# Bias rows as one product, weight tiles placed in turns, and early work reordered in a two-layer block with an expert stage

**Trace summary.** The page is one execution under the profiler, slowest core; times in us unless marked ns, Lnnn a source line. Parts: engine busy times, 40 slices in busy tenths (PEclk is TensorE's granted clock), DMA queues, the critical chain, the costliest instruction groups (busy, mean ns, idle before and its releaser), DMA issues.

```text
span 2038.3 us, 26505 instructions
## 1 busy us (share of the span) xinstructions
PE 1965.7 (96%) x10834; PEld 1056.4 (52%) x10834; DVE 747.8 (37%) x2087; ACT 425.6 (21%) x1083; POOL 100.1 (5%) x84
## 2 busy tenths in 40 slices
PE   8999999999999999999999999999999999899997
PEld 7754567885865566885463333333333333333334
DVE  4569675212768677212143222211222122112213
ACT  2161465211042465211121000000000000000003
POOL 0021220000022121000000000000000000000000
PEclk9999999999999999999999999999999999999999
DMA  7633212343543312345859999999999999999992
GB/s 252 244 138 125 84 43 84 124 165 124 207 165 124 114 53 71 116 146 194 301 203 384 427 428 428 430 429 428 429 431 428 431 428 432 431 427 427 427 421 94
DMA packets 98820, 552.29 MB, mean 271 GB/s; under 512 B 8686, under 2 KB 13202, under 8 KB 77715
## 3 DMA queue, kind: packets, MB, share of 16 engines
q1 hardware_dynamic: 98706, 550.66, 67.1%
HBM read 547.43 MB, written 3.21 MB: 270 GB/s over the span
## 4 chain that ended last, share of the span: by engine, by line
PE 81%; DMA 16%; DVE 2%; ACT 1%; issue 1%; SPq 0%; DVEq 0%; ACTq 0%
PE bank L647 28%; DMA region<-w_gate_up_dram 15%; PE bank L1232 14%; PE bank L1264 8%; PE bank L770 6%; PE bank L1006 3%; PE bank L991 3%; PE bank L1175 2%; PE bank L1161 2%; PE bank L1090 1%; PE bank L1219 1%; DMA region<-w_in_dram 1%; PE bank L850 1%; PE bank L907 1%; PE bank L874 1%
## 5 line engine op out<-in xcount | busy, mean ns | idle before, releaser
L647 PE MATMUL bank<-region 128*128 128x256 f32 (+2 forms) x2352 | 607.6, 419 | 8.2 <-DMA region<-w_in_dram 4.4
L647 PEld LDWEIGHTS bank<-region 128*128 128x128 f32 x2352 | 442.1, 191 | 162.5 <-issue 110.3
L1232 PE MATMUL bank<-region 128*64 128x512 f32 x1872 | 415.0, 597 | 24.0 <-DMA region<-w_gate_up_dram 23.2
L1232 PEld LDWEIGHTS bank<-region 128*64 128x64 f32 x1872 | 130.8, 137 | 304.0 <-issue 262.3
L2339 DVE TENSOR_SCALAR region<-bank 128x512 f32<-128x512 f32 x32 | 22.1, 691 | 681.0 <-PE bank L1232 681.0
L1264 PE MATMUL bank<-region 128*64 128x512 f32 x944 | 209.9, 595 | 9.5 <-issue 8.0
L1264 PEld LDWEIGHTS bank<-region 128*64 128x64 f32 x944 | 77.1, 137 | 122.8 <-issue 122.8
L770 PE MATMUL bank<-region 128*128 128x512 f32 x256 | 129.2, 607 | 0.0
L1674 ACT ACTIVATE region<-region 128x512 f32<-128x512 f32 x32 | 20.2, 630 | 512.4 <-DVE region L2339 512.4
L1678 ACT ACTIVATE region<-bank 128x512 f32<-128x512 f32 x32 | 19.1, 597 | 326.8 <-PE bank L1264 326.8
L1835 DVE SCALAR_TENSOR_TENSOR region<-region,layer_mem 128x256 f32<-128x256 f32 x192 | 78.0, 477 | 0.0
(11 more groups left out here) (347 smaller groups left out, 1942.8 us busy)
## 6 DMA issues: line engine op xcount, KB each, us to landing
region<-w_gate_up_dram SPq DMA_DIRECT2D x32, 4096.0 KB, 39.0
region<-w_down_dram SPq DMA_DIRECT2D x59, 2048.0 KB, 34.3
region<-w_gate_up_dram SPq DMA_DIRECT2D x53, 2048.0 KB, 21.3
region<-w_in_dram SPq DMA_DIRECT2D x44, 2048.0 KB, 8.0
layer_mem<-w_gate_up_dram SPq DMA_DIRECT2D x11, 2048.0 KB, 35.1
region<-w_out_dram SPq DMA_DIRECT2D x6, 2048.0 KB, 8.4
layer_mem<-w_down_dram SPq DMA_DIRECT2D x5, 2048.0 KB, 36.1
region<-rows_scratch SPq DMA_DIRECT2D x4, 2048.0 KB, 9.3
```

Source lines behind the costliest of these rows:

```text
L647: mm = pe.matmul(dst, lhs(k), w(k), start=(k == 0), stop=(k == n_k - 1))
L1232: mm = pe.matmul(pb[g][hf * 64:(hf + 1) * 64, :], XT[:, 2 * (j % 2) + kk, j // 2, :], wj[:, kk, c:c + NB], start=(first and j == 0 and kk ...
```

**Old kernel.**

| What | Value |
|---|---|
| Median of 3 runs | 2038.42 us (2038.29 to 2040.1) |
| The profiled execution's own time | 2040.03 us |
| Its span in the trace | 2038.3 us |
| TensorE (PE) matmuls busy | 1965.7 us, 96% |
| VectorE (DVE) busy | 747.8 us, 37% |
| ScalarE (ACT) busy | 425.6 us, 21% |
| GpSimd (POOL) busy | 100.1 us, 5% |
| Mean granted TensorE clock | 0.996 |
| Chain that ended last | PE 81%, DMA 16%, DVE 2%, ACT 1%, issue 1% |

**Computes.**

```python
# first block, layer l
h = rmsnorm(x, norm_w[l]); z = h @ w_in[l]        # q, k, v of both branches, gates
qkv = silu(short_conv(z_qkv, conv_w[l]))          # 5 taps along the tokens
lam = exp(sum(lp[0]*lp[1])) - exp(sum(lp[2]*lp[3])) + lambda_init
q, k = partial_rope(q, cos, sin), partial_rope(k, cos, sin)
x = x + merged @ w_out[l]
# second block
bias = rel_bias[t5_bucket(jnp.maximum(rel, 0) * dil)]   # 8 heads
s = s + bias.transpose(2, 0, 1)[:, None]
```

**Patch.** The eight bias products become one: VectorE copies the 33 x 8 table into 33 x 128 columns, sixteen per head, so that one product gives 128 rows (sixteen per head); ScalarE copies it once; one DMA stores it, reading each of the 128 rows eight times. The wait for the store moves from VectorE, ahead of the unit norms, to ScalarE, ahead of the first head's exponentials. The tiles of both layers are counted on through the three places, so that layer 1 begins in place 2. The first tile is loaded as two halves of 256 columns, and unit 0 waits only for the first. The lambda sums move from behind unit 8 to behind unit 3, the angles from behind unit 9 to behind unit 4, and the exponential and sines on ScalarE from ahead of the sigmoid of unit 10 to ahead of that of unit 5.

```diff
@@ -139,7 +139,7 @@
         ONCE = {
             "pe_once": ("vec_ps", "taps_ps", "gain_ps", "pool_ps", "pmix_ps", "pT_ps", "logits_ps", "rank_ps", "count_ps", "gatesT_ps"),
             "act_once": ("vec_sb", "taps_sb", "gain_sb", "lam_exp", "sincos", "pooled", "pmixed", "pT_sb", "gate_exp", "ple_sb", "gatesT"),
-            "dve_once": ("ones_set", "mix_gain", "lam_sums", "angles", "top_neg", "mask_sb", "gates_sb"),
+            "dve_once": ("ones_set", "lam_sums", "angles", "mix_gain", "top_neg", "mask_sb", "gates_sb"),
         }
 
         def once(signal):
@@ -316,7 +316,8 @@
         rr_in, rr = wk(16, 0.5).rearrange("p (t c) -> p t c", t=NT), wk(16.5, 0.5)
         bucket = wk(13)[0:33, :]
         gains = wk(8)[0:V_N - V_MIX, 0:P]
-        bias_at = [17, 18, 19, 20, 21, 10, 11, 12]
+        bias_rows = wk(17)
+        rel_wide = wk(18)[0:33, 0:P]
         U = units(wk(0))
         U64_f = [wk(1 + 0.5 * n, 0.5) for n in range(2)]
         U64 = [f.rearrange("p (u c) -> p u c", c=HALF) for f in U64_f]
@@ -389,15 +390,16 @@
         block = ctx.enter_context(nc.Block())
 
 
-        LAYER_TILES, seen = [], [0] * SLOTS
-        for pos in range(26):
-            slot = pos % LAYER_SLOTS
-            LAYER_TILES.append((slot, seen[slot]))
-            seen[slot] += 1
-        PER_LAYER = seen
+        LAYER_LOADS = 26
+
+        def layer_tile(l, pos):
+            k, slot = divmod(l * LAYER_LOADS + pos, LAYER_SLOTS)
+            return slot, k
+
+        IN_LAYERS = [len(range(slot, DEPTH * LAYER_LOADS, LAYER_SLOTS)) if slot < LAYER_SLOTS else 0 for slot in range(SLOTS)]
 
         MIX_SLOTS = (3, 4, 1, 2, 0, 5)
-        LOADED = [DEPTH * n + (k < 6) for k, n in enumerate(PER_LAYER)] + [0, 0]
+        LOADED = [n + (k < 6) for k, n in enumerate(IN_LAYERS)] + [0, 0]
         AHEAD = len(TURNS)
         PLE_SLOTS = TURNS[0:3]
 
@@ -491,9 +493,14 @@
 
             for l in range(DEPTH):
 
-                for pos in range(26):
-                    slot = LAYER_TILES[pos][0]
-                    load_tile(slot_w(slot), tile_src(l, pos).rearrange(lay, p=P), slot, tile_read(l, pos))
+                for pos in range(LAYER_LOADS):
+                    slot = layer_tile(l, pos)[0]
+                    src = tile_src(l, pos).rearrange(lay, p=P)
+                    if l == 0 and pos == 0:
+                        load(slot_w(slot)[:, :, 0:S], src[:, :, 0:S], "w_first")
+                        load_tile(slot_w(slot)[:, :, S:NB], src[:, :, S:NB], slot, tile_read(l, pos))
+                    else:
+                        load_tile(slot_w(slot), src, slot, tile_read(l, pos))
                     if l == 0 and pos == 0:
                         tap_rows()
                         wab_in(0, "wab_in")
@@ -514,10 +521,8 @@
                                  rows_scratch[rows_of:rows_of + 4 * H, :].rearrange("(o r) c -> o (r c)", o=1).broadcast_to([P, 4 * H * P]), name)
                     if l == 0 and pos == 6:
 
-                        sp.wait_ge(s("bias_rows"), H)
-                        for h0, h1 in ((0, 5), (5, H)):
-                            load(scratch[h0:h1].rearrange("h p n -> p h n"),
-                                 wk(bias_at[h0], h1 - h0).rearrange("p (h n) -> p h n", n=NB), "bias_stored")
+                        sp.wait_ge(s("bias_rows"), 1)
+                        load(scratch.rearrange("h (r i) n -> (h r) i n", i=H), bias_rows.unsqueeze(1).broadcast_to([P, H, NB]), "bias_stored")
 
             sp.wait_ge(s("z_gated"), 8 * DEPTH)
             load(grow_l, a["final_norm_w"].rearrange("(o n) -> o n", o=1).broadcast_to([P, D]), "fnorm_in")
@@ -533,7 +538,7 @@
             load(band, a["c_band"].rearrange("(t p) (g c) -> p t g c", p=P, g=4), "mix_in")
             load(count.rearrange("p (t c) -> p t c", t=NT), a["c_count"].rearrange("(t p) c -> p t c", p=P), "mix_in")
             load(wpool, a["w_pool_2"][0].rearrange("g p c -> p g c"), "mix_in")
-            sp.wait_ge(s("bias_stored"), 32)
+            sp.wait_ge(s("bias_stored"), 16)
             sp.wait_ge(s("x_final"), NT)
             for t in range(NT):
 
@@ -622,8 +627,8 @@
         def _(pe):
             def w_wait(l, pos):
 
-                slot, k = LAYER_TILES[pos]
-                pe.wait_ge(s(f"w_in_slot{slot}"), 16 * (l * PER_LAYER[slot] + k + 1))
+                slot, k = layer_tile(l, pos)
+                pe.wait_ge(s(f"w_in_slot{slot}"), 16 * (k + 1))
                 return slot_w(slot)
 
             def transpose16(src, n, ready=None, bank=0, between=None):
@@ -682,7 +687,10 @@
                     ab_product()
 
                 for u in range(12):
-                    if u % 2 == 0:
+                    if l == 0 and u == 0:
+                        pe.wait_ge(s("w_first"), 16)
+                        w = slot_w(layer_tile(0, 0)[0])
+                    elif u < 2 or u % 2 == 0:
                         w = w_wait(l, u // 2)
                     if u >= 4:
                         pe.wait_ge(s("qkv_sb"), l * 12 + u - 3)
@@ -700,14 +708,10 @@
                         mm.then_inc(s("rr_ps"), 1)
                         if l == 0:
                             ab_product()
-                    elif l == 0 and u in (6, 7):
+                    elif l == 0 and u == 7:
                         pe.wait_ge(s("const_in"), 16 * 9)
-                        await_once(pe, "taps_sb")
-                        for h in range(4 * (u - 6), 4 * (u - 5)):
-                            if h >= 2:
-                                pe.wait_ge(s("bias_rows"), h - 1)
-                            pe.matmul(pb[(4, 7)[h % 2]][:, :], rel[:, h:h + 1].broadcast_to([33, P]), bucket,
-                                      start=True, stop=True).then_inc(s("bias_ps"), 1)
+                        pe.wait_ge(s("rel_wide"), 1)
+                        pe.matmul(pb[4][:, :], rel_wide, bucket, start=True, stop=True).then_inc(s("bias_ps"), 1)
                     if u == 2:
                         pe.wait_ge(s("g_sb"), l + 1)
                         if l == 0:
@@ -765,7 +769,7 @@
                     if parts[0] == 0:
                         w_wait(l, 12 + j)
                         pe.wait_ge(s("z_low"), hb + n)
-                    w = slot_w(LAYER_TILES[12 + j][0])
+                    w = slot_w(layer_tile(l, 12 + j)[0])
                     for k in parts:
                         mm = pe.matmul(pb[3][:, :], hT[:, k, t * P:(t + 1) * P], w[:, k, :], start=(k == 0), stop=(k == KC - 1))
                     if parts[-1] == KC - 1:
@@ -1409,11 +1413,10 @@
                     act.activation(E_all[:, n], E_all[:, n], ACT.Exp, scale=-1.0).then_inc(s("gd_ex"), 1)
 
                 for u in range(12):
-                    if l == 0 and u in (7, 8):
-                        for h in range(4 * (u - 7), 4 * (u - 6)):
-                            act.wait_ge(s("bias_ps"), h + 1)
-                            act.activation(wk(bias_at[h]), pb[(4, 7)[h % 2]][:, :], ACT.Copy).then_inc(s("bias_rows"), 1)
-                    if l == 0 and u == 11:
+                    if l == 0 and u == 8:
+                        act.wait_ge(s("bias_ps"), 1)
+                        act.activation(bias_rows, pb[4][:, :], ACT.Copy).then_inc(s("bias_rows"), 1)
+                    if l == 0 and u == 6:
                         await_once(act, "lam_sums")
                         act.activation(lam_s, lam_s, ACT.Exp).then_inc(once("lam_exp"), 1)
                         await_once(act, "angles")
@@ -1531,6 +1534,8 @@
                     if n > 0:
                         query_state(n - 1)
                         z_ln()
+                    elif l == 0:
+                        act.wait_ge(s("bias_stored"), 16)
                     attention_exps(n)
                     if n > 0:
                         z_last()
@@ -1869,12 +1874,16 @@
                     elif u == 5:
                         dve.wait_ge(s("gpT_ps"), l + 1)
                         dve.tensor_copy(gpT, pb[5][0:64, P:2 * P]).then_inc(s("gpT_sb"), 1)
+                        if l == 0:
+                            dve.wait_ge(s("const_in"), 16 * 9)
+                            dve.tensor_copy(rel_wide.rearrange("p (h r) -> p h r", h=H),
+                                            rel[:, :].unsqueeze(2).broadcast_to([33, H, P // H])).then_inc(s("rel_wide"), 1)
                     elif l == 0 and u == 6:
                         await_once(dve, "gain_sb")
                         dve.tensor_tensor(vec[:, V_MIX:V_MIX + KC], vec[:, V_MIX:V_MIX + KC], vec[:, V_FIN:V_FIN + KC], ALU.mult).then_inc(once("mix_gain"), 1)
-                    elif l == 0 and u == 8:
+                    elif l == 0 and u == 3:
                         lambda_sums()
-                    elif l == 0 and u == 9:
+                    elif l == 0 and u == 4:
                         angle_rows()
                     elif l == 0 and u == 11:
                         lambda_ends()
@@ -1973,8 +1982,6 @@
```

(2 more changed lines are left out.)

**Predicted.** The prediction took TensorE to bound the kernel where the change acts, in the first 130 us. Its terms, 6.5 (products) + 2.0 (first tile) + 1.6 (layer's tile wait) - 0.5 (new waits) = 9.6 us, gave 2028.8 us, range 2025.5 to 2033.0.

**Outcome.** Run time went down by 0.62%.

The changed kernel took 2026.37 us (median of 4 runs, 2025.93 to 2027.67), beside 2038.95 us for the kernel before in the same session (4 runs, 2038.29 to 2040.1). The ratio is 0.9938, with a 95% interval of 0.9922 to 0.9953: 12.6 us less. The profiled executions have spans of 2038.3 and 2024.6 us, 13.7 us apart; the one of before was at the slow end of its four runs. In a later session 19 executions of the kernel before had a median of 2039.65 us, beside which 2026.37 us would be 13.3 us less.

What follows compares the result with a forecast made beforehand.

Steps and rivals of the forecast that it cites:

- the mechanism that was to give most, TensorE's own queue: First 130 us: TensorE's matmuls run nearly without a break, so what leaves its queue shortens the kernel if nothing behind waits.
- the argument on the first unit: Start: the first unit took 8.83 us, later ones about 7.1; part runs at lower speed, so starting sooner may buy only part.
- The sum: Whole kernel: 6.5 + 2.0 + 1.6 - 0.5 = 9.6 us less, giving 2028.8 us.
- Seven of eight bias products leave TensorE's queue: Bias products, two pieces of 3.72 us in the chain: one product costs 0.93 us, so 6.5 us go.
- The first tile is loaded in halves: Start: half the tile should land some 3 us sooner and cover the 2.8 us wait; 2.0 us taken, between 1.4 and 2.8.
- The weight tiles take their places in turns: Second layer's first tile: it no longer waits for the last product before it, so a 1.6 us wait goes.
- VectorE and ScalarE follow with the moved lambda and angle work: Units 3 to 5 absorb the moved work, as VectorE idled 26.0 us for TensorE; its late chain before the norms shortens enough.
- the allowance: New small waits: 0.5 us allowed, taken off the gain.
- The store's wait on ScalarE is over before it is reached: The bias store's wait on ScalarE: should be over long before it is reached.
- The expert stream shifts as it is: Expert loads: released by TensorE's own progress, so their stream should shift with it.
- The forecast way to a slower kernel: Experts: shifted stream falls out of step, the 23.2 us wait for gate and up tiles doubles, 2052.0 us; slower by over 0.2%: 0.03.

**Why the kernel became faster, and where the prediction was off.**

The main cause: TensorE, which was busy without a break where the change acts, has 6.4 us less of products in its queue there, and no longer runs at half speed behind them. The eight bias products and the lowered clock after them are 8.1 of the 13.7 us between the spans of the two traces; with the bias part alone on the old kernel, 7.0 us went (2039.76 to 2032.76 us). The other parts are the start (3.1 us), the wait between the layers (1.6 us), the wait of the norm sums (0.9 us) and 0.2 us of small ones.

The prediction was 2028.8 us, with a range of 2025.5 to 2033.0 us; the kernel took 2026.37 us. The direction was right, and so was the mechanism that was to give most, TensorE's own queue. The lowered clock was missed, and the argument on the first unit was wrong. The sum was 9.6 us where the medians of 2038.95 and 2026.37 us are 12.6 us apart, and the two traces 13.7 us. What the sum lacked all lay on one side, some 4 us by the traces; the time is inside the range, 0.9 us above its lower end, because the range was wide there, and not because a term stood for it. Point by point, in terms of the traces:

- **Seven of eight bias products leave TensorE's queue, 6.5 us.** Right for the products themselves: 7.44 us in the chain before, 1.05 us after, 6.4 us. Missed: the granted clock fell to 0.64 in the 4 us behind the second four, to 1.2 GHz at its lowest, and the 144 instructions there took 36.45 us where they take 34.76 us now, 1.7 us. The trace before showed it, in a stretch where TensorE counts as fully busy. With the one product computed eight times in a row, and nothing waited for, the kernel took 2037.59 us, 10.4 us of span above the changed one, of which about 4 us are clock; with seven of the eight replaced by products of 128 rows it took 2032.22 us at a full clock. How much the clock gave in the change is less sure than the 6.4 us: 1.7 us by the rows, 0.6 us by the medians of the bias part alone.
- **The first tile is loaded in halves, 2.0 us between 1.4 and 2.8.** It gave 3.1 us, more than its own upper bound. The wait for the tile went as forecast, but another of 1.0 us, for VectorE's copy of the transposed input, stood behind it, so the start comes only 1.7 us sooner. The argument that the first unit's slow time would stay, so that starting sooner buys only part, failed: the first unit went from 8.83 to 7.14 us. With one load again the kernel took 2029.13 us, and both the wait (2.88 us) and the slow first unit (8.83 us) were back. Together 3.4 us, of which 0.3 go in the wait for the second tile. That the short wait is what keeps the unit fast is likely and not shown: in one of five executions with it the unit was slow all the same (9.09 us).
- **The weight tiles take their places in turns, so that the second layer's first tile no longer waits for the last product before it, 1.6 us.** Right: the wait is gone and the lead of the changed kernel (how much sooner it comes to the same instruction) grows from 12.2 to 13.8 us between the layers. This rests on the traces (a wait of 1.6 and 1.3 us in the two with the old places, none in the six with the new); the part was not run by itself.
- **VectorE and ScalarE follow with the moved lambda and angle work, minus 0.5 us for new waits.** They followed, and a wait of 0.6 us of the norm sums for ScalarE went too, worth 0.9 us with its restart, so the allowance had the wrong sign. With the lambda and angle work back in its late place the kernel took 2028.33 us and that wait was back; of the 1.4 us between the spans 0.9 us are this wait, and the rest is the wait for the second tile, which varies from one execution to the next. So the move did not carry the gain. VectorE takes up the moved work with nothing to spare: in the changed kernel it waits for no other engine from 49.7 to 75.7 us.
- **The store's wait on ScalarE is over before it is reached.** It shows in no list of waits after; right.
- **The expert stream shifts as it is.** Right: ahead of and behind it the lead is 13.8 and 13.6 us. The forecast way to a slower kernel, a doubled wait for expert tiles, did not come; that wait went from 23.2 to 21.6 us, without effect on the end.

The parts do not add up when they are undone one by one. With the eight products back in the otherwise changed kernel it took 2037.60 us, 10.6 us of span more, not 8.1. The moved lambda and angle work makes VectorE late with unit 5, ScalarE's sigmoid of that unit waits for it (2.06 us), and behind it the copies that the products wait for (1.0 us); and the first unit was slow in that execution (1.4 us).

The Trainium skill, "TensorE: Matmul & The Clock Gate", section "What's actually happening", has a monitor set the clock from how busy the engine has been. The start agrees with it: in each of the three traces with the first tile as one load, an idle time of 2.6 to 2.9 us stands ahead of a first unit of 8.83 to 9.73 us. The narrow products do not fit it if busy means that instructions run, since they ran without a gap while the clock fell; here the measurement decides. The same section of the Trainium skill says that the slow start is run-variable ("the same kernel measures 6, 11, or 14 cold-MMs", matmuls at the lower clock). The durations agree: with the first tile in halves the first unit took 7.14 us in four traces and 9.09 us in a fifth, though the granted clock of that fifth reads 1.00.

**What to carry to other kernels.**

Read the granted clock in short stretches beside the busy time: a stretch that is fully busy may run at half speed, and the work behind a burst of small products or behind a wait may be what pays. When rows of an operand are all the same, one product with the different rows side by side gives what a row of products gave, and a DMA can repeat the rows in its reading. Before an early wait is priced, look for the next one that stands right behind it, and say what the engine's clock does when it goes.

**What the hardware showed that was not expected.**

- Eight products of 33 rows in a row, with no wait, brought the granted clock to 0.58, 0.50 and 0.64 in the three stretches of 4 us from 74 to 86 us, with TensorE busy throughout; with seven of the eight replaced by products of 128 rows it stayed at 1.00. One narrow product alone left it at 1.00. Four of them did so in two places (behind 66.5 us in the kernel before, and behind 78.5 us in the changed kernel with the eight products put back) and lowered it in two (behind 77.4 us in the former, and behind 64.9 us in the latter, where TensorE had also waited 1.0 us; 0.64 in the lowest stretch of 4 us of each). What decides between these is open, and so is whether it is the number of rows or the mostly zero data.
- The first unit may be slow while the granted clock shows 1.00: the executions with a first unit of 9.09 and 9.73 us have a clock of 1.00 from 10 to 20 us in the profile. Between 12 and 14 us the first of them counts 6 instructions, and the changed kernel 11, both at 1.00. So the clock column does not show each slow stretch; the time of one unit does.
